# Feed-forward and projection inputs stored even tokens first, and read by TensorE from two halves in turn

**Profile.** How to read it: one execution, slowest core, us unless ns; L and a number is a source line. 1 busy time by engine, 2 the same in 40 slices (tenths; PEclk the granted TensorE clock), 3 DMA queues, 4 the chain that set the end, 5 groups by cost and what they waited for, 6 DMA issues and landing times.

```text
span 2003.3 us, 31119 instructions
## 1 busy us (share of the span) xinstructions
PE 1985.9 (99%) x12577; PEld 1974.0 (99%) x12577; DVE 885.3 (44%) x1536; ACT 492.1 (25%) x883; POOL 98.0 (5%) x156
## 2 busy tenths in 40 slices
PE   8999999999999999999999999999999999999998
PEld 8999999999999999999999999999999999999998
DVE  6523433433333338512677865434333333343244
ACT  5311210221121124333444523202211221111022
POOL 1000000000000013100000032000000000000001
PEclk9999999999999999999999999999999999999999
DMA  6102201220121012211111322012201210120102
GB/s 213 44 20 63 63 21 42 63 63 21 42 63 56 7 51 70 77 42 43 33 32 62 112 67 64 22 43 63 63 21 42 63 57 7 61 63 21 52 1 87
DMA packets 144178, 105.10 MB, mean 52 GB/s; under 512 B 6376, under 2 KB 136248, under 8 KB 144120
## 3 DMA queue, kind: packets, MB, share of 16 engines
q1 hardware_dynamic: 144032, 104.27, 17.0%
q10 hardware_dynamic: 88, 0.02, 0.0%
HBM read 95.36 MB, written 8.92 MB: 52 GB/s over the span
## 4 chain that ended last, share of the span: by engine, by line
PE 98%; DVE 1%; ACT 0%; DMA 0%; SPq 0%; issue 0%; POOL 0%; DVEq 0%
PE bank L202 31%; PE bank L207 30%; PE bank L208 30%; PE bank L206 1%; PE bank L204 1%; PE bank L2101 0%; PE bank L2100 0%; PE bank L2103 0%; PE bank L2087 0%; PE bank L662 0%; PE bank L924 0%; DMA vector_rows<-in_cache_conv 0%; PE bank L2130 0%; PE bank L669 0%; PE bank L2067 0%; PE bank L143 0%
## 5 line engine op out<-in xcount | busy, mean ns | idle before, releaser
L202 PE MATMUL bank<-in_hi,w_hi 128*128 128x352 f32 x2256 | 735.7, 326 | 1.3 <-DVE in_lo L1197 0.8
L208 PE MATMUL bank<-in_hi,w_lo 128*128 128x352 f32 x2256 | 723.8, 321 | 0.0
L207 PE MATMUL bank<-in_lo,w_hi 128*128 128x352 f32 x2256 | 723.7, 321 | 0.0
L202 PEld LDWEIGHTS bank<-in_hi,w_hi 128*128 128x128 f32 x2256 | 423.8, 188 | 3.9 <-DVE in_lo L1197 1.1
L207 PEld LDWEIGHTS bank<-in_lo,w_hi 128*128 128x128 f32 x2256 | 424.7, 188 | 1.2
L208 PEld LDWEIGHTS bank<-in_hi,w_lo 128*128 128x128 f32 x2256 | 423.5, 188 | 0.0
L407 DVE TENSOR_TENSOR ffn_hidden<-ffn_silu,bank 128x352 f32<-128x352 f32 x132 | 68.8, 521 | 656.9 <-PE bank L208 577.6
L202 PE MATMUL bank<-ffn_hidden_hi,ffn_w_hi_more 128*128 128x352 f32 x1056 | 340.7, 323 | 0.7 <-DVE x L418 0.7
L418 DVE SCALAR_TENSOR_TENSOR x<-bank,x 128x352 f32<-128x352 f32 x528 | 266.4, 524 | 154.2 <-PE bank L208 107.0
L207 PE MATMUL bank<-ffn_hidden_lo,ffn_w_hi_more 128*128 128x352 f32 x924 | 296.6, 321 | 0.0
L208 PE MATMUL bank<-ffn_hidden_hi,ffn_w_lo_more 128*128 128x352 f32 x924 | 296.6, 321 | 0.0
(11 more groups left out here) (224 smaller groups left out, 1477.6 us busy)
## 6 DMA issues: line engine op xcount, KB each, us to landing
raw<-in_ffn_w_gate SPq DMA_DIRECT2D x44, 512.0 KB, 3.9
ffn_raw_more<-in_ffn_w_down SPq DMA_DIRECT2D x44, 512.0 KB, 5.2
raw<-in_w_in SPq DMA_DIRECT2D x24, 512.0 KB, 3.9
raw<-in_ffn_w_up SPq DMA_DIRECT2D x22, 512.0 KB, 5.0
ffn_raw_more<-in_ffn_w_up SPq DMA_DIRECT2D x22, 512.0 KB, 5.2
x_parked<-x SPq DMA_DIRECT2D x3, 1408.0 KB, 5.6
x<-x_parked SPq DMA_DIRECT2D x3, 1408.0 KB, 10.9
raw<-in_w_out SPq DMA_DIRECT2D x8, 512.0 KB, 4.4
```

Source lines behind the costliest of these rows:

```text
L202: pe.matmul(out, w_hi, in_hi, start=first, stop=False)
L207: pe.matmul(out, w_hi, in_lo, start=False, stop=False)
L208: return pe.matmul(out, w_lo, in_hi, start=False, stop=last)
```

**Timings so far.**

- median of three runs: 2004.03 us (2003.4 to 2007.42)
- span of the profiled execution: 2003.3 us
- TensorE matmuls busy: 1985.9 us, 99% of the span, 12,577 instructions
- TensorE weight loads busy: 1974.0 us, 99%
- VectorE busy: 885.3 us, 44%
- ScalarE busy: 492.1 us, 25%
- granted TensorE clock, mean: 0.998 of 2.4 GHz
- chain of waits that ended last: TensorE 98%, VectorE 1%

**Computes.**

```python
x = x + 0.5 * swiglu(rmsnorm(x, g1), w_gate1, w_up1, w_down1)     # 1024 -> 2816 -> 1024
h = rmsnorm(x, g_mix)
p = h @ w_in                                                       # 1024 -> 3080
mix = concat(conv_mixer(p), mlstm_mixer(p))
x = x + mix @ w_out                                                # 1024 -> 1024
x = x + 0.5 * swiglu(rmsnorm(x, g2), w_gate2, w_up2, w_down2)
y = rmsnorm(x, g_final)

def swiglu(h, wg, wu, wd):
    return (silu(h @ wg) * (h @ wu)) @ wd
```

**Modification.** The moving tiles `in_hi`, `in_lo`, `h_hi` and `h_lo` hold a block's 352 tokens in another order: the 176 even tokens, then the 176 odd ones. The products read them through a view that takes one column from the first half, one from the second, and so on, so the columns reach TensorE in the order of the tokens, as before, and the results are unchanged; two columns that follow each other now lie 704 bytes apart, where they lay 4 bytes apart. The operations of VectorE that make `normed` and `hidden` read their inputs in order and write even and odd tokens to the two halves; the copies and subtractions that split those tiles go through them in the order in which they are stored. Where a split reads its source directly (a PSUM bank, or the mixer's output), it reads every second token. The weights, the matmuls' number and shape, and the order of the instructions are the same.

```diff
+def stored(ap):
+    return ap.rearrange("p (a n) -> p a n", a=2)
+def by_parity(ap):
+    return ap.rearrange("p (n a) -> p a n", a=2)
+def scattered(ap):
+    return ap.rearrange("p (a n) -> p n a", a=2)
+def in_pairs(ap):
+    return ap.rearrange("p (n a) -> p n a", a=2)
+def streamed(ap):
+    return ap.rearrange("p (a n) -> p n a", a=2)
...
 def products(pe, out, w_hi, w_lo, in_hi, in_lo, first=True, last=True, low_ready=None):
+    in_hi, in_lo = streamed(in_hi), streamed(in_lo)
     pe.matmul(out, w_hi, in_hi, start=first, stop=False)
...
 # norm_split_dve; the same in the first phase
-        dve.scalar_tensor_tensor(sh.norm.normed[:, i % 3, :], sh.x[:, k, block_columns(n % BLOCKS)],
-                                 sh.vectors[:, gain + k:gain + k + 1], sh.norm.inv_rms[:, :],
+        dve.scalar_tensor_tensor(scattered(sh.norm.normed[:, i % 3, :]), in_pairs(sh.x[:, k, block_columns(n % BLOCKS)]),
+                                 sh.vectors[:, gain + k:gain + k + 1], in_pairs(sh.norm.inv_rms[:, :]),
...
 # hidden_act and hidden_of
-                act.activation(h_hi[:, j, :], hidden[:, j, :], ACT.Copy).then_inc(s.hidden_high, 1)
+                act.activation(stored(h_hi[:, j, :]), stored(hidden[:, j, :]), ACT.Copy).then_inc(s.hidden_high, 1)
...
-                dve.tensor_tensor(hidden[:, j, :], silu[:, j, :], up_bank[j][:, 0:BLK], ALU.mult
+                dve.tensor_tensor(scattered(hidden[:, j, :]), in_pairs(silu[:, j, :]), in_pairs(up_bank[j][:, 0:BLK]), ALU.mult
...
-                dve.tensor_tensor(h_lo[:, j, :], hidden[:, j, :], h_hi[:, j, :].bitcast(FP32),
+                dve.tensor_tensor(stored(h_lo[:, j, :]), stored(hidden[:, j, :]), stored(h_hi[:, j, :].bitcast(FP32)),
...
 # mix_high, mix_low
-            act.activation(sh.in_hi[:, k, block_columns(b)], mixed(k, b), ACT.Copy).then_inc(o.mix_high, 1)
+            act.activation(stored(sh.in_hi[:, k, block_columns(b)]), by_parity(mixed(k, b)), ACT.Copy
+                           ).then_inc(o.mix_high, 1)
```

More of the change, by code:

```diff
@@ L168, in low @@
         dve.wait_ge(sh.norm_high, i + 1)
-        dve.tensor_tensor(sh.in_lo[:, i % KT, block_columns(n % BLOCKS)], sh.norm.normed[:, i % 3, :],
-                          sh.in_hi[:, i % KT, block_columns(n % BLOCKS)].bitcast(FP32), ALU.subtract
+        dve.tensor_tensor(stored(sh.in_lo[:, i % KT, block_columns(n % BLOCKS)]), stored(sh.norm.normed[:, i % 3, :]),
+                          stored(sh.in_hi[:, i % KT, block_columns(n % BLOCKS)].bitcast(FP32)), ALU.subtract
                           ).then_inc(sh.norm_low, 1)
@@ L193, in norm_split_act @@
         act.wait_ge(sh.scaled, i + 1)
-        act.activation(sh.in_hi[:, k, block_columns(n % BLOCKS)], sh.norm.normed[:, i % 3, :], ACT.Copy
+        act.activation(stored(sh.in_hi[:, k, block_columns(n % BLOCKS)]), stored(sh.norm.normed[:, i % 3, :]), ACT.Copy
                        ).then_inc(sh.norm_high, 1)
 def products(pe, out, w_hi, w_lo, in_hi, in_lo, first=True, last=True, low_ready=None):
+    in_hi, in_lo = streamed(in_hi), streamed(in_lo)
     pe.matmul(out, w_hi, in_hi, start=first, stop=False)
@@ L746, in scale @@
             dve.wait_ge(raw_copied_act, BLOCK_LAST_TILE[b])
-        dve.scalar_tensor_tensor(normed[:, i % 3, :], sh.x[:, k, block_columns(b)],
-                                 sh.vectors[:, V_FFN1 + k:V_FFN1 + k + 1], inv_rms[b][:, :], ALU.mult, ALU.mult
+        dve.scalar_tensor_tensor(scattered(normed[:, i % 3, :]), in_pairs(sh.x[:, k, block_columns(b)]),
+                                 sh.vectors[:, V_FFN1 + k:V_FFN1 + k + 1], in_pairs(inv_rms[b][:, :]), ALU.mult, ALU.mult
                                  ).then_inc(scaled, 1)
@@ L753, in low_half @@
         dve.wait_ge(high, i + 1)
-        dve.tensor_tensor(sh.in_lo[:, k, block_columns(b)], normed[:, i % 3, :],
-                          sh.in_hi[:, k, block_columns(b)].bitcast(FP32), ALU.subtract).then_inc(low, 1)
+        dve.tensor_tensor(stored(sh.in_lo[:, k, block_columns(b)]), stored(normed[:, i % 3, :]),
+                          stored(sh.in_hi[:, k, block_columns(b)].bitcast(FP32)), ALU.subtract).then_inc(low, 1)
     def high_half(act, b, k):
@@ L759, in high_half @@
         act.wait_ge(scaled, i + 1)
-        act.activation(sh.in_hi[:, k, block_columns(b)], normed[:, i % 3, :], ACT.Copy).then_inc(high, 1)
+        act.activation(stored(sh.in_hi[:, k, block_columns(b)]), stored(normed[:, i % 3, :]), ACT.Copy
+                       ).then_inc(high, 1)
     def raw_dve(dve, t, half=0):
@@ L797, in _ @@
             dve.wait_ge(high, k + 1)
-            dve.scalar_tensor_tensor(sh.in_lo[:, k, block_columns(0)], bank[k][:, 0:BLK],
+            dve.scalar_tensor_tensor(stored(sh.in_lo[:, k, block_columns(0)]), by_parity(bank[k][:, 0:BLK]),
                                      sh.vectors[:, V_FFN1 + k:V_FFN1 + k + 1],
-                                     sh.in_hi[:, k, block_columns(0)].bitcast(FP32), ALU.mult, ALU.subtract
+                                     stored(sh.in_hi[:, k, block_columns(0)].bitcast(FP32)), ALU.mult, ALU.subtract
                                      ).then_inc(low, 1)
@@ L846, in _ @@
             act.wait_ge(scaled, k + 1)
-            act.activation(sh.in_hi[:, k, block_columns(0)], bank[k][:, 0:BLK], ACT.Copy,
+            act.activation(stored(sh.in_hi[:, k, block_columns(0)]), by_parity(bank[k][:, 0:BLK]), ACT.Copy,
                            scale=sh.vectors[:, V_FFN1 + k:V_FFN1 + k + 1]).then_inc(high, 1)
@@ L1196, in mix_low @@
             dve.wait_ge(o.mix_high, high_count[b, k])
-            dve.tensor_tensor(sh.in_lo[:, k, block_columns(b)], mixed(k, b),
-                              sh.in_hi[:, k, block_columns(b)].bitcast(FP32), ALU.subtract).then_inc(o.mix_low, 1)
+            dve.tensor_tensor(stored(sh.in_lo[:, k, block_columns(b)]), by_parity(mixed(k, b)),
+                              stored(sh.in_hi[:, k, block_columns(b)].bitcast(FP32)), ALU.subtract).then_inc(o.mix_low, 1)
     def add(dve, b, d):
```

**Forecast.** TensorE was taken to bound the kernel: 2,004 us plus 11,880 matmuls x 0.1467 us gave 3,747 us. With part of it hidden in the 12 ns overhead per matmul, the forecast was 3,700 us, range 2,000 to 3,800.

**Outcome.** New time over old: 0.9519, so faster.

The changed kernel takes 1,908.76 us (1,907.68 to 1,909.79, four runs) against 2,004.68 us of the kernel before in the same comparison: a ratio of 0.9519, 95% interval 0.9506 to 0.9533, so 95.9 us faster.

The account below looks back on a forecast made before the run.

Parts of the forecast that it names:

- TensorE's pace decides: TensorE's 11,880 matmuls at 158.5 ns take 1,883 us of the span; each nanosecond per matmul is worth 11.9 us.
- a hop at each column halves the pace: Moving-tile reads hopping 704 bytes fetch one useful column per access, adding 146.7 ns per matmul, to about 305 ns.
- The way to the other side: The 12 ns above pure column time is a conflict two halves avoid: 1,864 us; chance of faster 0.17.
- The work on VectorE: Scattered writes doubling the two main groups' 68.8 and 31.6 us add 100 us, at most a few on the path.

**Why the prediction was wrong.**

**The main cause.** Reading the moving tile from two halves in turn, alone, brought the kernel from 2,003.9 to 1,892.8 us (ratio 0.9438, interval 0.9422 to 0.9454); the scattered writes and the new storage, alone, brought it to 2,020.8 us. The gain is TensorE's read order, and the work that prepares the order in storage, on VectorE above all, gives a seventh of it back.

**That TensorE's pace decides: held.** The prediction counted 11,880 matmuls at 158.5 ns and said each nanosecond is worth 11.9 us. Its 158.5 was 100 us over a count that held two matmuls in flight at the start of the stretch; by the starts the pace was 159.0 ns. With the read order alone it was 149.2; 9.8 ns x 11,880 is 116.4 us, and 111.1 were measured. The rest was given back outside the steady stretches, by the starts some 1 us in the first 70 us and some 4 in the mixer.

**That a hop at each column halves the pace: failed.** This is the step that made the forecast of 3,700 us. It took one column per access as soon as two columns that follow each other are not neighbours, and so added 146.7 ns to each matmul. The figure was near for some hops: with every second column read, a step of 8 bytes, a matmul took 312 ns, and with every fourth, 16 bytes, 319, where 305 had been forecast. It was wrong for this one: two halves in turn took 9.8 ns off, from 159.0 to 149.2 ns. The prediction judged the order by the distance of each column from the one before it, and that distance does not decide: hops of 704 bytes between two halves, and hops of at most 16 bytes in groups of eight columns read 0, 4, 1, 5, 2, 6, 3, 7, both ran at 149.2 ns.

**The way to the other side had the right sign and nearly the right size.** The prediction gave 0.17 to a faster kernel, and its strongest way there was that the 11.8 ns above the pure column time of 146.7 ns (12.3 by the starts) are a conflict of the straight read that two halves avoid. With two halves, 9.8 of these 12.3 ns are gone, and so is the spread: straight, matmuls start 155 to 167 ns apart, from two halves nearly all 149 or 150. Whether what went is a conflict, and with what, no run shows. The profile before had shown a pace that was 8% off a column per cycle at the full clock of 2.4 GHz, with next to no wait beside it; that was room, and the prediction treated it as a fixed overhead.

**The work on VectorE: mis-sized.** The prediction allowed 100 us on an engine that idles and a few microseconds on the path. The two groups grew by 32.4 and 12.0 us, and the changed kernel is 16.0 us slower than the one with the read order alone. Of these, 12.2 us are one wait, 65 times about 0.19 us, and the remaining 4 were not traced: TensorE has only a few products between the high and the low half of `hidden`, and the instruction of VectorE that feeds both had become 246 ns longer. How long VectorE idled ahead of that instruction said nothing about the slack behind it.

The Trainium skill, "Vector Engine (DVE) Microarchitecture Reference", section "Measured stream behaviour on trn2", puts a destination that hops 4 KiB at every element at 1.71 ns per column, where contiguous streams take 1.054, which is 0.66 ns more. The trace agrees for hops of 704 bytes: (767 - 521) / 352 = 0.70 ns per column.

**What fits the orders, and is not shown.** This is a supposition fitted to the runs afterwards; none was made to test it. Suppose that even and odd columns of the moving tile are fetched as two streams, and that each holds a piece of 16 bytes, four words, until its next column lies in another. Then the number of times that a stream must change its piece in 352 columns orders the runs:

| order of the read | changes | ns per matmul, by the starts |
|---|---|---|
| two halves in turn | 88 | 149.2 |
| groups of eight: 0, 4, 1, 5, 2, 6, 3, 7 | 88 | 149.2 |
| straight | 176 | 159.0 |
| groups of four: 0, 2, 1, 3 | 176 | 159.0 |
| four quarters in turn | 352 | 187 |
| pairs from two halves in turn | 352 | 226 |
| every second column, 8 bytes apart | 352 | 312 |
| every fourth column, 16 bytes apart | 352 | 319 |

It puts all eight in three classes without an exception, and leaves the differences within the last class open. That the straight read's loss varies from matmul to matmul may point to a meeting with another access. The trace of the kernel before shows that no other engine is needed for the loss: between 100 and 700 us, in the 993 distances in which no VectorE, ScalarE or GpSimd instruction and no DMA packet was under way, the mean is 159.1 ns, as it is over all (159.0). The weight load is the nearest that is left, but a load that read one column 128 times left the pace at 160.0 ns, and a load of columns 32 bytes apart took 338 ns in place of 188 and set the pace itself, at 243 ns. Whether the straight read loses the time alone or in meeting the weight load stays open, and so does whether the loss goes with the matmul or with its columns.

The Trainium skill, "Advanced Engine Details and Errata", section "SBUF Cachelines", speaks of lines of 16 bytes, of at least two hits on a line to hide the access time, and of a penalty where each access goes to another line. The step of 16 bytes agrees, with each column in another line and 319 ns a matmul. The step of 8 bytes does not: two columns in a row lie in each line, and a matmul still took 312 ns. Nor do two halves in turn, if lines are counted column by column: each column lies in another line than the one before, and a matmul took 149.2 ns, less than the straight read with its four columns to a line (159.0). The measurement decides.

**What to carry to other kernels.**

When TensorE is full, nothing waits and the pace is still some per cent off one column per cycle, the order in which the 4-byte moving tile is read is worth a trial: the bare view in the read, results aside (the columns then stand under other tokens), is a single line and gives the size of the gain before anything is rebuilt around it. The alternation can be as local as groups of eight columns; a step of 8 bytes or pairs taken in turn cost far more than they could bring (312 and 226 ns a matmul, against 159 straight). The writer that prepares the order pays per element, here 0.70 ns, so look for the consumer that waits on it within a few matmuls, not at the writer's idle share.

**What was not expected of the hardware.**

- A straight read of 352 four-byte columns is not the fastest: 159.0 ns against 149.2 for two places in turn, at a granted clock of 1.00 in both.
- Two places 16 bytes apart do as well as two 704 bytes apart (149.2 ns in both). With the places 8 bytes apart and two words in each run (0, 2, 1, 3) the gain is gone, at 159.0.
- Weight columns at a step of 32 bytes lengthen a weight load from 188 to 338 ns, which no longer hides behind 352 columns: 243 ns a matmul.
